# Sums of the seven-product groups on VectorE, first products between the last up units

**Profile.** One profiled execution on the slowest core, in us unless ns is written; L12 is line 12 of the kernel. 1 busy time (PEld: TensorE's weight loads), 2 busy tenths in 40 slices (PEclk: granted clock), 3 DMA queues, 4 the chain that ended last, 5 costly groups with the idle time before them and its releaser, 6 DMA issues.

```text
span 1384.2 us, 26540 instructions
## 1 busy us (share of the span) xinstructions
PE 1363.6 (99%) x10776; PEld 1283.9 (93%) x10776; DVE 1033.7 (75%) x1694; ACT 690.5 (50%) x1554; POOL 210.8 (15%) x224
## 2 busy tenths in 40 slices
PE   9999999999999999999999999999999999999999
PEld 6888888999999999999988888889899999999999
DVE  5688677479888788678765746576897887878885
ACT  5543434466553354252565655645665553563550
POOL 0000000200000000000400000001200543342540
PEclk9999999999999999999999999999999999999999
DMA  9654542344445443535333323113244223222222
GB/s 380 242 175 144 181 150 84 102 150 132 159 145 168 175 160 131 182 119 191 122 143 107 132 94 115 64 63 122 92 138 138 84 69 96 88 92 92 77 80 96
DMA packets 38017, 182.44 MB, mean 132 GB/s; under 512 B 4294, under 2 KB 6854, under 8 KB 26632
## 3 DMA queue, kind: packets, MB, share of 16 engines
q1 hardware_dynamic: 22984, 126.98, 26.4%
q0 software_dynamic: 14912, 53.78, 11.2%
HBM read 172.82 MB, written 7.91 MB: 131 GB/s over the span
## 4 chain that ended last, share of the span: by engine, by line
PE 84%; DVE 8%; ACT 3%; issue 3%; DMA 1%; POOL 0%; SPq 0%; DVEq 0%; ACTq 0%; POOLq 0%
PE ps L819 24%; PE ps L821 24%; PE ps L820 24%; DVE w_lo L1974 2%; PE ps L1285 2%; PE ps L1335 1%; DVE cv L2475 1%; PE ps L1244 1%; DVE t_lo L2007 1%; PE ps L1307 1%; PE ps L1078 1%; PE ps L1074 1%; ACT cv L1789 1%; PE ps L1065 1%; DVE xT L2183 1%
## 5 line engine op out<-in xcount | busy, mean ns | idle before, releaser
L821 PE MATMUL ps<-h_hi,w_lo 128*128 128x272 f32 x2048 | 592.9, 289 | 0.0
L819 PE MATMUL ps<-h_hi,w_hi 128*128 128x272 f32 x1952 | 569.9, 292 | 7.4 <-ACT up L1732 4.4
L820 PE MATMUL ps<-h_lo,w_hi 128*128 128x272 f32 x1952 | 562.0, 288 | 0.0
L821 PEld LDWEIGHTS ps<-h_hi,w_lo 128*128 128x128 f32 x2048 | 385.6, 188 | 0.0
L819 PEld LDWEIGHTS ps<-h_hi,w_hi 128*128 128x128 f32 x1952 | 368.1, 189 | 17.6 <-issue 10.9
L820 PEld LDWEIGHTS ps<-h_lo,w_hi 128*128 128x128 f32 x1952 | 368.6, 189 | 1.0 <-issue 1.0
L1974 DVE TENSOR_TENSOR w_lo<-w_raw,w_hi 128x2048 fp32r<-128x2048 f32 (+3 forms) x96 | 200.5, 2089 | 53.7 <-ACT w_hi L1397 52.8
L1397 ACT CAST w_hi<-w_raw 128x2048 fp32r<-128x2048 f32 (+3 forms) x97 | 162.1, 1676 | 134.9 <-PE ps L821 107.9
L2183 DVE SCALAR_TENSOR_TENSOR xT<-ps,ada,xT 128x272 f32<-128x272 f32 (+2 forms) x288 | 107.1, 408 | 66.5 <-PE ps L821 65.9
L819 PE MATMUL ps<-act_hi,w_hi 128*128 128x274 f32 (+1 forms) x524 | 152.2, 290 | 1.1 <-ACT ps L1430 0.8
L820 PE MATMUL ps<-act_lo,w_hi 128*128 128x274 f32 (+1 forms) x524 | 151.6, 289 | 0.0
(11 more groups left out here) (329 smaller groups left out, 2274.1 us busy)
## 6 DMA issues: line engine op xcount, KB each, us to landing
w_raw<-in_wst SPq DMA_DIRECT2D x72, 1024.0 KB, 4.8
a_raw<-in_ada_r POOLq DMA_DIRECT2D x56, 512.5 KB, 4.3
w_raw<-in_wst SPq DMA_DIRECT2D x28, 768.0 KB, 4.3
a_raw<-in_ada_g POOLq DMA_DIRECT2D x24, 512.0 KB, 3.6
a_pro<-in_ada_p SPq DMA_DIRECT2D x8, 1024.0 KB, 16.6
v_raw<-in_wst SPq DMA_DIRECT2D x8, 1024.0 KB, 8.1
w_raw<-in_wst SPq DMA_DIRECT2D x10, 512.0 KB, 4.4
xT<-in_xT SPq DMA_DIRECT2D x4, 544.0 KB, 5.2
```

The source lines that it names most:

```text
L819: mm(out, lhs_hi, rhs_hi, start=first, stop=False, skip_group_check=skip)
L820: mm(out, lhs_hi, rhs_lo, start=False, stop=False, skip_group_check=skip)
L821: return mm(out, lhs_lo, rhs_hi, start=False, stop=last, skip_group_check=skip)
```

**Starting point.**

| | before |
|---|---|
| time, median of 3 runs | 1386.44 us (1386.37 to 1386.69) |
| profiled execution | 1385.95 us, its span 1384.2 us |
| granted TensorE clock, mean | 0.998 |
| TensorE (PE) busy | 1363.6 us, 99% |
| VectorE (DVE) busy | 1033.7 us, 75% |
| ScalarE (ACT) busy | 690.5 us, 50% |
| GpSimd (POOL) busy | 210.8 us, 15% |

**Task.**

```python
D_MODEL, D_FF, CONV_W = 1024, 2816, 3

def conv_ffn(h, conv_state, w_in, conv_w, conv_b, w_out):
    T = h.shape[1]
    up = jnp.einsum('btd,de->bte', h, w_in)
    padded = jnp.concatenate([conv_state.astype(up.dtype), up], axis=1)
    conv = conv_b + conv_w[0] * padded[:, 0:T]
    for j in range(1, CONV_W):
        conv = conv + conv_w[j] * padded[:, j:j + T]
    u, gate = jnp.split(conv, 2, axis=-1)
    y = jnp.einsum('btf,fd->btd', jax.nn.silu(gate) * u, w_out)
    return y, padded[:, T:]
...
            f, cst_new = conv_ffn(h, cst, ffn_w_in[i], ffn_conv_w[i], ffn_conv_b[i], ffn_w_out[i])
            xs[grp] = x + gt2[:, None, :] * f
```

**Modification.** The four sums of activations and the four sums of weights are issued by VectorE; GpSimd's code for them is gone. The sums of activations stand in three parts after the convolutions of three tiles, those of weights inside the step that makes the remainder of A22. A22 is split ahead of A11 and A12, and the splits of the summed activations come half a block later. On TensorE the first product stands ahead of the third up unit, and products 5 and 2 ahead of the fourth. VectorE adds the results of products 5, 2 and 6 into `xT` ahead of the last convolution of the up block.

```diff
...
 SEVEN_COLS = [slice(0, HALF + 2), slice(HALF, T + 2)]
-SEVEN_HEAD = [(0, 5), (0, 2), (0, 6), (0, 3)]
+SEVEN_HEAD = [(0, 6), (0, 3)]
 SEVEN_TURN = [[(i, 1), (i - 1, 7), (i, 5), (i, 2), (i - 1, 4), (i, 6), (i, 3)] for i in range(1, 4)]
...
     elif _b + 1 in GROUPS:
-        UNITS += [(_b, 0, 0), (_b, 0, 1), (_b, 1, 0), (_b + 1, 1, None), (_b, 1, 1)]
+        UNITS += [(_b, 0, 0), (_b, 0, 1), (_b + 1, 1, None), (_b, 1, 0), (_b + 1, 5, None), (_b + 1, 2, None), (_b, 1, 1)]
         UNITS += [(_b + 1 + i, p, None) for i, p in sum(SEVEN_TURN, SEVEN_HEAD)]
...
         e = lambda i, p: out.append(seven_unit(n0 + i, p))
-        for p in (5, 6, 2, 7, 3):
+        for p in (5, 2, 6, 3, 7):
             e(0, p)
...
 
-SUM_SPLITS = {(1, 1, 3, 0): (1, 3), (1, 1, 3, 1): (2, 4), (1, 2, 3, 0): (1, 3), (1, 2, 3, 1): (2, 4), (1, 3, 1, 1): (1, 3), (1, 3, 2, 0): (2, 4)}
+SUMS_AT = {(1, c, 2, 0): 0 for c in (1, 2)}
+SUMS_AT.update({(1, c, 2, 1): 1 for c in (1, 2)})
+SUMS_AT.update({(1, c, 3, 0): 2 for c in (1, 2)})
+SUMS_AT.update({(1, 3, 0, 1): 0, (1, 3, 1, 0): 1, (1, 3, 1, 1): 2})
+SUM_SPLITS = {(1, c, 3, 1): (1, 3) for c in (1, 2)}
+SUM_SPLITS.update({(1, c, 4, 0): (2, 4) for c in (1, 2)})
+SUM_SPLITS.update({(1, 3, 1, 1): (1, 3), (1, 3, 2, 0): (2, 4)})
 
...
 
-            step = Steps(pool, t_step)
-            ptt = pool.tensor_tensor
-
-            def act_sums(c):
-                if c:
-                    pool.wait_ge(unit_done, LAST_U[GROUPS[c - 1] + 3] + 1)
-                else:
-                    pool.wait_ge(arow_ok, ROWS_DONE)
-                pool.wait_ge(act_ok, FT + C0[c] + CH[c])
-                hi = lambda kh, half: f32(act_part(act_hi, c, kh, half))
-                lo = lambda kh, half: f32(act_part(act_lo, c, kh, half))
-                whole = lambda i: t_raw[i][:, :, :]
-                step.then(ptt(whole(3), hi(0, 0), lo(0, 0), ALU.add))
-                step.then(ptt(whole(1), whole(3), hi(0, 1), ALU.subtract))
-                ptt(whole(1), whole(1), lo(0, 1), ALU.subtract).then_inc(t_sum_ok, 1)
-                step.then(ptt(whole(2), hi(1, 0), lo(1, 0), ALU.add))
-                ptt(whole(3), whole(2), whole(3), ALU.subtract).then_inc(t_sum_ok, 1)
-                pool.wait_ge(t_sum_ok, 4 * c + 2)
-                ptt(whole(2), whole(2), whole(1), ALU.subtract).then_inc(t_sum_ok, 1)
-                pool.wait_ge(t_sum_ok, 4 * c + 3)
-                step.then(ptt(whole(4), hi(1, 1), whole(2), ALU.subtract))
-                ptt(whole(4), whole(4), lo(1, 1), ALU.add).then_inc(t_sum_ok, 1)
-
-            def weight_sums(n):
-                k = SEVEN_K[n]
-                slot, count = loaded_at(n)
-                pool.wait_ge(w_in[slot], count)
-                raw_ = lambda q: place(w_raw, n, q)
-                ptt(raw_("S1"), raw_("A21"), raw_("A22"), ALU.add).then_inc(s_sum_ok, 1)
-                if k >= 3:
-                    pool.wait_ge(unit_done, seven_unit(BN[SEVEN[k - 3]], 4) + 1)
-                ptt(seven_extra(s_raw, n, "S3"), raw_("A11"), raw_("A21"), ALU.subtract).then_inc(s_sum_ok, 1)
-                pool.wait_ge(s_sum_ok, 4 * k + 2)
-                ptt(raw_("S2"), raw_("A22"), seven_extra(s_raw, n, "S3"), ALU.subtract).then_inc(s_sum_ok, 1)
-                pool.wait_ge(s_sum_ok, 4 * k + 3)
-                pool.wait_ge(s_lo_ok, 5 * k + 2)
-                ptt(raw_("S4"), raw_("A12"), raw_("S2"), ALU.subtract).then_inc(s_sum_ok, 1)
-
-            for c in range(3):
-                act_sums(c)
-                for i in range(4):
-                    weight_sums(GROUPS[c] + i)
 
...
                             mm(ps[:, SEVEN_BANKS[i]["b"], 0:HALF + 2], h_hi[:, 0, 0:P], h_hi[:, 0, 0:HALF + 2], start=True, stop=True)
-                    pe.wait_ge(s_lo_ok, 5 * k + 1)
+                    pe.wait_ge(s_lo_ok, 5 * k + 2)
                     bank_free(u)
...
                         if n + 1 in GROUPS:
-                            units(us[0:3])
+                            units(us[0:2])
                             product(n + 1, 1)
+                            unit(us[2])
+                            product(n + 1, 5)
+                            product(n + 1, 2)
                             unit(us[3])
...
                 act.wait_ge(unit_done, slots_done(HI_PREV[n]) + 1)
+                act.copy(hi_cols(n, 0, 2 * QC), low_cols(w_raw, n, 0, 2 * QC)).then_inc(s_hi_ok, 1)
+
+            def split_a22(n):
+                k = SEVEN_K[n]
                 slot, count = loaded_at(n)
                 act.wait_ge(w_in[slot], count)
-                act.copy(hi_cols(n, 0, 2 * QC), low_cols(w_raw, n, 0, 2 * QC)).then_inc(s_hi_ok, 1)
-
-            def split_a22(n):
-                k = SEVEN_K[n]
                 if k >= 3:
...
             def split_seven(n):
+                split_a22(n)
                 split_both(n)
-                split_a22(n)
                 split_sums(n, ("S1", "S3", "S2"))
...
                             closing = n + 1 in GROUPS
+                            if closing and t == 1:
+                                seed(n + 1)
                             if BL[n] not in PAIR_OF:
...
                                 head_in(BU[n][2], 1, l, tile)
-                            if closing and t == 0:
-                                split_sums(n + 1, ("S4",))
-                            if closing and t == 1:
-                                seed(n + 1)
                             act.wait_ge(unit_done, u1 + 1)
...
                                 split_both(n + 2)
-                                split_a22(n + 2)
+                                split_sums(n + 2, ("S1",))
                             b1 = ps[:, U_BANK[u1], :]
...
                             if t == 1 and closing:
-                                split_sums(n + 2, ("S1", "S3", "S2"))
+                                split_sums(n + 2, ("S3", "S2"))
                             elif t == 1 and n + 2 in GROUPS:
-                                split_seven(n + 2)
+                                split_both(n + 2)
+                                split_sums(n + 2, ("S1", "S3", "S2", "S4"))
+                            elif t == 0 and n + 2 in GROUPS:
+                                split_a22(n + 2)
                             elif t == (0 if BL[n] in PAIR_OF else 1):
...
                                 act.copy(act_hi[:, c % 2, 2 * (b // 2) + t, :], cv[:, 0, t, :]).then_inc(act_hi_ok, 1)
+                                if closing and t == 0:
+                                    split_a22(n + 2)
                         ub += 1
...
                 if part == "A11":
-                    dve.wait_ge(s_hi_ok, 5 * k + 1)
+                    dve.wait_ge(s_hi_ok, 5 * k + 2)
                     dve.wait_ge(s_sum_ok, 4 * k + 2)
...
                 elif part == "A22":
-                    dve.wait_ge(s_hi_ok, 5 * k + 2)
+                    slot, count = loaded_at(n)
+                    dve.wait_ge(w_in[slot], count)
+                    raw_ = lambda q: place(w_raw, n, q)
+                    TT(raw_("S1"), raw_("A21"), raw_("A22"), ALU.add).then_inc(s_sum_ok, 1)
                     if k >= 3:
                         dve.wait_ge(unit_done, seven_unit(BN[SEVEN[k - 3]], 4) + 1)
+                    TT(seven_extra(s_raw, n, "S3"), raw_("A11"), raw_("A21"), ALU.subtract).then_inc(s_sum_ok, 1)
+                    dve.wait_ge(s_sum_ok, 4 * k + 2)
+                    TT(raw_("S2"), raw_("A22"), seven_extra(s_raw, n, "S3"), ALU.subtract).then_inc(s_sum_ok, 1)
+                    dve.wait_ge(s_hi_ok, 5 * k + 1)
                     TT(seven_lo(n, "A22"), place(w_raw, n, "A22"), f32(seven_hi(n, "A22")), ALU.subtract).then_inc(s_lo_ok, 1)
+                    dve.wait_ge(s_lo_ok, 5 * k + 1)
+                    dve.wait_ge(s_sum_ok, 4 * k + 3)
+                    TT(raw_("S4"), raw_("A12"), raw_("S2"), ALU.subtract).then_inc(s_sum_ok, 1)
                 elif part == "S1":
...
                     TT(seven_lo(n, "S3"), seven_extra(s_raw, n, "S3"), f32(seven_hi(n, "S3")), ALU.subtract).then_inc(w_lo_ok, 1)
+
+            def act_sum(c, part):
+                hi = lambda kh, half: f32(act_part(act_hi, c, kh, half))
+                lo = lambda kh, half: f32(act_part(act_lo, c, kh, half))
+                whole = lambda i: t_raw[i][:, :, :]
+                if part == 0:
+                    if c:
+                        dve.wait_ge(unit_done, LAST_U[GROUPS[c - 1] + 3] + 1)
+                    else:
+                        dve.wait_ge(arow_ok, ROWS_DONE)
+                    dve.wait_ge(act_ok, FT + C0[c] + CH[c])
+                    step.then(TT(whole(3), hi(0, 0), lo(0, 0), ALU.add))
+                    step.then(TT(whole(1), whole(3), hi(0, 1), ALU.subtract))
+                    TT(whole(1), whole(1), lo(0, 1), ALU.subtract).then_inc(t_sum_ok, 1)
+                elif part == 1:
+                    step.then(TT(whole(2), hi(1, 0), lo(1, 0), ALU.add))
```

(36 more changed lines are left out.)

**Predicted.** The prediction took TensorE, busy for 99% of the span, as the bound. Waits of 3.1 us for xT and 2.5 us for ScalarE's copy gave 5.6 us: 1386.4 - 5.6 = 1380.8 us, range 1376.5 to 1386.0 us.

**Effect.** Slower: a run takes 0.87% more time than it did.

| | before | after |
|---|---|---|
| time, median | 1386.57 us (1386.37 to 1387.26, 4 runs) | 1398.78 us (1397.93 to 1399.76, 4 runs) |
| ratio to before | | 1.0087, 95% interval 1.007 to 1.0105 |
| profiled execution, its span | 1385.95 us, 1384.2 us | 1398.72 us, 1396.9 us |
| granted TensorE clock, mean | 0.998 | 0.995 |
| TensorE (PE) busy | 1363.6 us | 1367.6 us |

A forecast was written before the change was run, and what follows sets the result against it.

The forecast's parts named there:

- only TensorE's idle gaps can be won: Whole kernel: TensorE is busy for 99% of the span with its work unchanged, so only idle gaps can shrink.
- VectorE's work stays even, since GpSimd's instructions slowed it: VectorE: convolution steps take 0.79 us with GpSimd quiet, 1.42 us beside its sums; relief about offsets the added sums.
- The prediction's own terms: VectorE: 13 + 15 = 28 us freed over 64 convolution steps; added sums 26 us, and 29 us at most.
- an amount without a price on the weight remainders: VectorE's weight remainders: more time freed beyond the 28 us once GpSimd's sums go, with no size given.
- the waits for xT go and most of those for ScalarE's copy: TensorE in the seven-product groups: 3.1 us for xT gone, half to two thirds of 4.4 us for the copy.
- the order helps: Groups: earlier xT additions and two products before the last up unit keep TensorE working while ScalarE and VectorE catch up.
- a full VectorE inside the groups is the strongest way to a slower kernel: Six seven-product turns: four more 0.55 us sums each, a third showing, add about 4 us; 1390.5 us; slower had 0.10.
- The slower case: VectorE nearly full in the groups, its added sums showing while gaps elsewhere stay: 1390.5 us; chance of slower 0.10.
- a gain upstream: TensorE's waits for ScalarE's copy of the up units: half to two thirds of 4.4 us gone, counted as 2.5 us.

**Why the prediction was wrong.**

It said 1380.8 us, a gain of 5.6 us, 0.70 for faster and 0.10 for slower; measured were 1398.8 us, a loss of 12.2 us. The loss comes from the new order and not from the sums: with all sums left on GpSimd the new order alone gave 1399.0 us, and with the sums on VectorE in the old order the kernel took 1385.8 us.

**That only TensorE's idle gaps can be won: held.** Its matmuls are the same, and the whole difference is in its waits, which rose from 8.3 to 17.5 us, and in its clock, 3.4 us. The prediction had no term for the clock.

**That VectorE's work stays even, since GpSimd's instructions slowed it: held.** The convolution steps fell from 1.195 and 1.273 to 0.79 us, 28.5 us saved; the kernel's VectorE time is 1033.5 against 1033.7 us. The prediction's own terms did not come to even: 28 us saved, and an amount without a price on the weight remainders, against 26 + 29 = 55 us of sums. Measured, the sums took 50.6 us, since the long ones took 1.01 us each and not 1.21 us, and what the convolution steps did not pay, some 20 us, was saved on other instructions, most on the remainders of weights of 2048 columns (the kernel before, then the changed one, from 1060 us on):

```profile
L1974 DVE TENSOR_TENSOR w_lo<-w_raw,w_hi 128x2048 fp32r<-128x2048 f32 x12 | 33.7, 2812 | 1.7 <-ACT w_hi L1397 1.7
L1944 DVE TENSOR_TENSOR w_lo<-w_raw,w_hi 128x2048 fp32r<-128x2048 f32 x12 | 27.5, 2289 | 1.8 <-ACT w_hi L1364 1.8
```

With the sums on VectorE and TensorE's order untouched the kernel took 1385.8 us, ratio 0.9995 (0.9986 to 1.0004): by itself the move of the sums makes no difference that can be told. The slowing shows once more in the kernel with the new order and GpSimd's sums, where GpSimd and VectorE alternate (start, length in us; L1995 and L2003 make remainders of weights on VectorE, L807 and L809 are sums on GpSimd):

```profile
1122.41 1.34 DVE L1995 TENSOR_TENSOR w_lo<-w_raw,w_hi 128x384 fp32r<-128x384 f32 x1
...
1123.30 1.33 POOL L807 TENSOR_TENSOR s_raw<-w_raw 128x384 f32<-128x384 f32 x1
1123.68 1.36 DVE L2003 TENSOR_TENSOR w_lo<-w_raw,w_hi 128x384 fp32r<-128x384 f32 x1
1124.71 1.21 POOL L809 TENSOR_TENSOR w_raw<-w_raw,s_raw 128x384 f32<-128x384 f32 x1
```

A subtraction of 384 columns takes 1.34 us there and 0.55 us with GpSimd silent. The Trainium skill, page "SBUF — State Buffer", section "SBUF: two separate sides", says that VectorE with two SBUF inputs and a GpSimd operation that reads SBUF take turns on one port pair, one blocking the other for its whole instruction; these rows agree.

**That the waits for xT go and most of those for ScalarE's copy: held.** 3.1 us to nothing, and 4.4 to 1.2 us. But the copy's part is won by the sums and not by the order: with the sums moved and the old order its waits were 1.2 us too, with the new order and GpSimd's sums 3.4 us. Nor was it the convolution that the copy waited for. In the kernel before, it stood each time behind ScalarE's cast of the gated product, which waited 5.4, 4.9 and 3.8 us for VectorE, and ahead of the gating VectorE was at a remainder of 2048 columns (4.07, 3.10 and 2.28 us). The waits for xT were 1.8 us with the sums moved alone and 1.4 us with the order alone.

**That the order helps, because two products ahead of the last up unit give TensorE work while ScalarE and VectorE catch up: this step failed, and it carries the result.** The new order costs 12 to 13 us on either engine's sums (1399.0 against 1386.6 us of the kernel before, 1398.8 against 1385.8 us). Of this, products 5 and 2 ahead of the fourth up unit are the main part: put back, with VectorE's additions of their results, they gave 1390.2 us, 8.6 us less. The other 4.4 us go when the first product and ScalarE's seed copy follow too. The first product put back alone gave 1397.8 us, 1.0 us less with ranges that overlap. Of the 8.6 us about half is waits (17.5 to 13.2 us in the profiled executions) and 3.4 us clock, two of three slow stretches.

The fourth up unit is not filler that can be put off. On it hang ScalarE's copies and the last convolution, and, since the last up block shares its buffer with a group's second block, the casts of that block's A11 and A12. The order puts the 18 matmuls of two products ahead of that unit, 2.3 us at the 320 in 40 us of a full stretch (1040 to 1080 us of the kernel before), and their own waits with them. ScalarE then waited 4.3 us for it, and VectorE, busy for 3.93 of 4.00 us in the slice from 1140 us, waited too. In the changed kernel's timeline (L2186 adds to xT, L1953 is A11's remainder of the second block, L1370 ScalarE's cast):

```profile
1129.81 1.03 DVE L2186 SCALAR_TENSOR_TENSOR xT<-ps,ada,xT 128x272 f32<-128x272 f32 x3
1132.73 0.56 DVE L1953 TENSOR_TENSOR w_lo<-w_raw,w_hi 128x384 fp32r<-128x384 f32 x1 [1.89 <-ACT w_hi L1370]
```

From there VectorE had the convolution and the gating, eleven additions and remainders and the five operations of the step with the weight sums to do before A11's remainder of the third block, which started at 1143.88 us and let TensorE go on at 1144.49 us, 2.0 us late. With the sums on VectorE and the old order the same remainder started 3.1 us earlier:

```profile
1140.81 0.55 DVE L1950 TENSOR_TENSOR w_lo<-w_raw,w_hi 128x384 fp32r<-128x384 f32 x1
```

Between the fourth unit and the first product of the third block TensorE had nine products to run instead of eleven: the work that was to hide ScalarE and VectorE had been spent early. The first product itself was asked for one up unit sooner, before its remainder was there: VectorE finished A11's remainder at 1121.42 us, TensorE had been ready 1.58 us before its start at 1121.48 us. With the sums on VectorE and the old order that unit of work lay between, and no such wait was seen.

**That a full VectorE inside the groups is the strongest way to a slower kernel, 4 us: the mechanism is there, the price was too low, and it is not what decided.** In the old order the sums bring 6.3 us of waits for A11's remainder, and other gaps shrink by as much. In the new order a remainder of A11 moved ahead in VectorE's queue won 1.3 us by the medians (1397.5 us): 8.6 us of waits for it became 7.4 us of waits for additions to xT.

**The range, 1376.5 to 1386.0 us, lacked the order as a risk.** The slower case was built on the sums alone. The trace of before had the numbers: in the first group A11's remainder was ready at 1120.7 us and the first product started at 1125.1 us, a slack of 4.4 us.

```profile
1120.18 0.55 DVE L1983 TENSOR_TENSOR w_lo<-w_raw,w_hi 128x384 fp32r<-128x384 f32 x1
```

```profile
1125.09 0.30 PE L819 MATMUL ps<-act_hi,w_hi 128*128 128x274 f32 x1
```

The order took an up unit from it (24 matmuls, 3.0 us), VectorE's chain ended 0.7 us later, and TensorE came 2.3 us earlier, since its two waits for ScalarE's copy ahead of the group (1.25 and 1.08 us) were gone: 4.4 - 3.0 - 0.7 - 2.3 = -1.6 us, and the wait measured is 1.58 us. What the prediction booked as a gain upstream was taken back at the first product.

Behind the waits the clock took 3.4 us more: three slices near 0.6 instead of one, counted from 1000 us on. They follow waits of 2.01, 3.17 and 2.00 us; another wait of 2.00 us, in the first group, was followed by none. The Trainium skill, page "TensorE: Matmul & The Clock Gate", section "Part 1: The HAM clock gate", says that idleness halves the clock and activity gives it back; the three slices, each behind a wait, agree. In the kernel with the old order and VectorE's sums, whose longest wait from 1060 us on is 1.25 us, no slice fell under 0.99 there.

**What to carry to other kernels.**

Independent work is good filler only where nothing hangs on what it puts off: before a unit is moved back, follow who waits for it, its buffer's next user included, and not only for what it waits. When an engine next to the bottleneck is nearly full, a wait taken away by reordering can come back at the next duty, as it did here (8.6 us for A11's remainder became 7.4 us for additions to xT, and 6.6 us at the first product became 7.9 us at ScalarE's seed copy). What helped here was an earlier start of VectorE's chain, 1390.2 us with two products back behind the fourth unit. When a change has two parts, time them apart: here the sums were neutral and the order cost all.

**What was not expected of the hardware.**

Waits of 2 to 3 us can cost more than themselves: in the groups of the changed kernel three of four waits of 2.0 us or more were followed by a 4 us slice at a granted clock of 0.58 to 0.61, which costs about 1.7 us. It is no rule: with the first product alone put back there were six such waits and two such slices, and with A11's remainder moved ahead the clock fell behind waits of 1.62 and 1.87 us (0.77 and 0.80, 0.86 and 0.71 in the slices from 1144 and 1232 us) and not behind one of 3.17 us. And moving 211 - 92 = 119 us of GpSimd's arithmetic to VectorE left VectorE's busy time unchanged to 0.2 us: what its other instructions gained with GpSimd silent (28.5 us on the convolution steps, 6.2 us on the remainders of 2048 columns) paid for 72 more instructions.
